# Two-layer mixed-attention model on one core: modulation tiles moved into the layer-norm gaps, bias table and small transfers placed later in the front

### What does this kernel compute?

```python
def run_layer(x, c, mixer, ...):
    sh, sc, g = adaln(c, w_ada_mix_l, b_ada_mix_l)
    h = x * (1 + sc) + sh
    o, state = mixer(split_heads(h @ w_in_l))   # dilated, top-k and differential heads, bias by distance
    x = layer_norm(DN_ALPHA * x + (1 + g) * (o @ w_o_l), ln1_g_l, ln1_b_l)
    sh, sc, g = adaln(c, w_ada_mlp_l, b_ada_mlp_l)
    h = x * (1 + sc) + sh
    f = jnp.square(jax.nn.relu(h @ w_up_l)) @ w_down_l
    x = layer_norm(DN_ALPHA * x + (1 + g) * f, ln2_g_l, ln2_b_l)
    return x, state
```

### Which lines change?

Per layer norm with a gap, four more modulation tiles (`MORE`, `MORE2`) are computed in the gap; they have homes of their own in `big` and `zT` and do not pass through the ring. The turn of the first four is issued after the first two slices of the matmuls that follow, the turn of the second four after the next dense tile. In the front, the bias table's matmuls stand behind the last turn, in a form that fills 128 partitions; the table is stored in two transfers of 128 rows each. The small transfers `first` are issued behind the second group's row copy, and `consts` behind the fourth. Six transposes of the unit matrix stand ahead of the first half of the index queries.

```diff
-GAP2 = [some("mix", l + 1, 20, ADA_T) if l + 1 < DEPTH else [] for l in range(DEPTH)]
+GAP2 = [some("mix", l + 1, 16, 20) if l + 1 < DEPTH else [] for l in range(DEPTH)]
+MORE = [some("mlp", l, 20, ADA_T) for l in range(DEPTH)]
+MORE2 = [some("mix", l + 1, 20, ADA_T) if l + 1 < DEPTH else [] for l in range(DEPTH)]
 def mlp_tiles(l):
     dense = some("up", l, 0, UP_T) + some("down", l, 0, DOWN_T)
-    mix = some("mix", l + 1, 0, 20) if l + 1 < DEPTH else []
-    return dense[:4] + weave(dense[4:8], some("mlp", l, 20, ADA_T)) + weave(dense[8:60], mix) + dense[60:]
+    mix = some("mix", l + 1, 0, 16) if l + 1 < DEPTH else []
+    return dense[:8] + weave(dense[8:60], mix) + dense[60:]
...
+        more = [[x[:, KD * P * m:KD * P * (m + 1)].rearrange("p (k m) -> p k m", k=KD) for m in range(4)]
+                for x in (big[:, 6 * KD * P:], zT[:, :, :].rearrange("p z t -> p (z t)"))]
-        dist_s = nc.dram_tensor("dist_sample", [H, REP, NDIST], F32, kind="Internal").ap()
+        dist_s = nc.dram_tensor("dist_sample", [REP * H, NDIST], F32, kind="Internal").ap()
...
# sync queue, behind the loads of the first four up tiles
+                for t in MORE[l]:
+                    load_more(t, 0)
                 for t in MIXOUT[l][RING:] + GAP[l]:
                     load(t)
...
+                        if MORE2[l] and d in (53, 55, 56, 57):
+                            load_more(MORE2[l][max(0, d - 54)], 1)
# ScalarE
             for dst, src in begin:
                 act.dma_start(dst, src).then_inc(ld_begin, 16)
-            for dst, src in first:
-                act.dma_start(dst, src).then_inc(ld_first, 16)
...
             for g in range(4):
                 ada_out(FIRST[4 * g + 3])
                 if g == 1:
-                    act.wait_ge(zeroed, 2)
-                    for dst, src in consts:
-                        act.dma_start(dst, src).then_inc(ld_const, 16)
-                    act.wait_ge(lam_sum, 1)
-                    act.activation(ls[:], ls[:], ACT.Exp).then_inc(lam_exp, 1)
+                    for dst, src in first:
+                        act.dma_start(dst, src).then_inc(ld_first, 16)
+            act.wait_ge(zeroed, 2)
+            for dst, src in consts:
+                act.dma_start(dst, src).then_inc(ld_const, 16)
+            act.wait_ge(lam_sum, 1)
+            act.activation(ls[:], ls[:], ACT.Exp).then_inc(lam_exp, 1)
             act.wait_ge(dist_sb, 3)
-            act.dma_start(dist_s, bass.AP(distb.tensor, distb.offset,
-                          [list(distb.ap[0]), [0, REP], [1, NDIST]])).then_inc(st_dist, 16)
+            for e in range(STORES):
+                act.dma_start(dist_s[P * e:P * e + P, :], distb).then_inc(st_dist, 16)
...
+                        ada_out((MORE, MORE2)[j][l][3])      # behind the eight hT of the norm
# TensorE
                 if n == 7:
+                    for i in range(6):
+                        pe.transpose(bank[0][:, 0:P], ident[:], ident[:])
                     for m, q in enumerate(INDEX[0]):
                         part_of_queries(m, q, range(KD // 2))
-                if n == 11:
-                    pe.wait_ge(ld_first, N_FIRST)
-                    for c, (u0, u1) in enumerate(DIST):
-                        pe.matmul(dist_ps_at(c), relb[:], big[0:34, u0:u1], start=True, stop=True).then_inc(dist_ps, 1)
             ada_turn(3)
+            pe.wait_ge(rel_again, 1)
+            for c, (u0, u1) in enumerate(DIST):
+                pe.matmul(dist_ps_at(c), relrep[:], big[0:34, u0:u1], start=True, stop=True).then_inc(dist_ps, 1)
...
                 for t in GAP[l]:
                     n = ada_tile(t)
-                if GAP[l]:
-                    ada_turn(n)
+                for t in MORE[l]:
+                    turned = ada_tile(t)
...
                 for k in range(KD):
+                    if k == 2:
+                        ada_turn(n)
                     h_wait(l, 1, k)
# VectorE
             dve.wait_ge(ld_first, N_FIRST)
+            dve.tensor_copy(relrep[:].rearrange("k (r h) -> k r h", h=H),
+                            bass.AP(relb[:].tensor, relb[:].offset, [list(relb[:].ap[0]), [0, P // H], [1, H]])
+                            ).then_inc(rel_again, 1)
...
             ada_add(FIRST[11])
+            ada_add(FIRST[15])
+            dve.drain()
+            first_h(4, 5, 6, 7)
             for c, (u0, u1) in enumerate(DIST):
                 dve.wait_ge(dist_ps, c + 1)
                 dve.tensor_copy(distb[:, u0:u1], dist_ps_at(c)).then_inc(dist_sb, 1)
-            ada_add(FIRST[15])
-            dve.drain()
-            first_h(4, 5, 6, 7)
```

More of the change, by code:

```diff
@@ L127 @@
 STREAM = FIRST + [t for l in range(DEPTH) for t in (*(INDEX[l] if l == 0 else []), *PROJ[l], *RINGED[l], *MIXOUT[l], *GAP[l],
-                                                    *MLP[l][4:], *GAP2[l])]
+                                                    *MORE[l], *MLP[l][4:], *GAP2[l], *MORE2[l])]
 PLACE = {t: n for n, t in enumerate(STREAM)}
+HOUSED = {t: i for l in range(DEPTH) for m in (MORE[l], MORE2[l]) for i, t in enumerate(m)}
+RINGS = [t for n, t in enumerate(STREAM) if t not in HOUSED and not RING <= n < len(FIRST)]
+RING_AT = {t: n for n, t in enumerate(RINGS)}
 DIST0 = L - 1
@@ L134 @@
 REP = 16
+STORES = REP * H // P
 G = 32
@@ L234, in program @@
         onehot = big[0:34, 0:NDIST]
-        distb = big[0:H, 2048:2048 + NDIST]
+        distb = big[:, 2048:2048 + NDIST]
         qs = sb("qs", [P, 2, P])
@@ L284, in program @@
         relb = sb("relb", [34, H])
+        relrep = sb("relrep", [34, P])
         rep = sb("rep", [HI, 2 * HI * NT])
@@ L325, in program @@
         ld_wki = sem("ld_wki")
+        ld_more = [sem(f"ld_more{j}") for j in range(2)]
         ld_late = {i: sem(f"ld_late{i}") for i in HOMED}
@@ L341, in program @@
         dist_sb = sem("dist_sb")
+        rel_again = sem("rel_again")
         sig_exp = sem("sig_exp")
@@ L443, in dist_ps_at @@
         def dist_ps_at(c):
-            p0, (u0, u1) = 32 * (c // 2), DIST[c]
-            return bank[c % 2][p0:p0 + H, 0:u1 - u0]
+            u0, u1 = DIST[c]
+            return bank[(0, 1, 3)[c]][:, 0:u1 - u0]
         def in_bank(m):
@@ L487, in ring_at @@
         def ring_at(t):
-            n = PLACE[t]
-            return n if n < RING else n - len(FIRST) + RING
+            return RING_AT[t]
         def loaded(l, u):
@@ L501, in load @@
                 kind, l, i = t
[L502 to L506, removed]
+                r = ring_at(t)
+                if r >= RING:
+                    sp.wait_ge(tile_used, used(RINGS[r - RING]))
                 sp.dma_start(ring[:, r % RING].rearrange("p k m -> p (k m)"),
@@ L552, in load_c @@
                            (ld_ck, ld_cv)[half][u.s], which)
-            row = REP * NDIST
+            row = NDIST
             def load_bias(n):
@@ L561, in load_bias @@
                     sp.dma_start(sbias[e][at:at + NT, :],
-                                 bass.AP(dist_s.tensor, n * row + NT - 1, [[NDIST - 1, NT], [1, L]])).then_inc(ld_dist, 16)
+                                 bass.AP(dist_s.tensor, n * row + NT - 1, [[H * NDIST - 1, NT], [1, L]])).then_inc(ld_dist, 16)
                 elif n < HA + HB + 2 * HC:
@@ L566, in load_bias @@
                     sp.dma_start(sbias[r // HC][at:at + NT, :],
-                                 bass.AP(dist_s.tensor, (HA + HB + r // 2) * row + NT - 1, [[NDIST - 1, NT], [1, L]])
+                                 bass.AP(dist_s.tensor, (HA + HB + r // 2) * row + NT - 1, [[H * NDIST - 1, NT], [1, L]])
                                  ).then_inc(ld_dist, 16)
@@ L571, in load_bias @@
                     sp.dma_start(pbias[p0:P:P // REP],
-                                 bass.AP(dist_s.tensor, DIST0 - P - p0, [[NDIST - P // REP, REP], [row, H], [1, TP]])
+                                 bass.AP(dist_s.tensor, DIST0 - P - p0, [[H * NDIST - P // REP, REP], [row, H], [1, TP]])
                                  ).then_inc(ld_dist, 16)
@@ L600, in _ @@
                     if l == 0 and n == 3:
-                        sp.wait_ge(st_dist, 16)
+                        sp.wait_ge(st_dist, 16 * STORES)
                     if l == 0 and 0 <= n - 3 < N_DIST // 16:
@@ L676, in _, with load_more @@
                                  ).then_inc(ld_up[m], 16)
+                def load_more(t, j):
+                    kind, at, i = t
+                    sp.dma_start(more[j][HOUSED[t]].rearrange("p k m -> p (k m)"), a["tiles"][at * TILES + AT[kind] + i]
+                                 ).then_inc(ld_more[j], 16)
+                for t in MORE[l]:
+                    load_more(t, 0)
                 for t in MIXOUT[l][RING:] + GAP[l]:
@@ L1096, in ada_tile @@
                     tile = ahead[m]
+                elif t in HOUSED:
+                    j = 0 if t[0] == "mlp" else 1
+                    pe.wait_ge(ld_more[j], 64 * t[1] + 64 if j == 0 else 64 * t[1])
+                    tile = more[j][HOUSED[t]]
```

(13 more changed lines are left out.)

### What did one profiled run look like?

How to read it: one execution, slowest core, us unless ns; L and a number is a source line. 1 busy time by engine, 2 the same in 40 slices (tenths; PEclk the granted TensorE clock), 3 DMA queues, 4 the chain that set the end, 5 groups by cost and what they waited for, 6 DMA issues and landing times.

```text
span 1386.0 us, 23151 instructions
## 1 busy us (share of the span) xinstructions
PE 1300.4 (94%) x8038; PEld 809.5 (58%) x8038; DVE 496.0 (36%) x1444; ACT 258.4 (19%) x647; POOL 59.6 (4%) x265
## 2 busy tenths in 40 slices
PE   5988899988999999999999999999899999999998
PEld 2544356644566666666666444665456667767775
DVE  1102458876664111011112056777756411101113
ACT  0111124422213110000003212443220311100001
POOL 1000000000001000000001000000000100000000
PEclk9999899998999999999999999999899999999999
DMA  9989989999943768877863687999994366676663
GB/s 350 226 277 260 274 292 370 329 333 347 300 167 111 277 232 299 314 272 262 331 222 138 205 292 276 332 331 349 349 349 173 129 244 212 221 284 212 212 212 137
DMA packets 189646, 363.83 MB, mean 262 GB/s; under 512 B 22928, under 2 KB 140440, under 8 KB 187866
## 3 DMA queue, kind: packets, MB, share of 16 engines
q1 hardware_dynamic: 155040, 345.62, 72.4%
q10 hardware_dynamic: 34490, 16.74, 5.0%
HBM read 354.20 MB, written 58.40 MB: 298 GB/s over the span
## 4 chain that ended last, share of the span: by engine, by line
PE 76%; DVE 9%; DMA 6%; DVEq 3%; issue 2%; ACT 2%; SPq 2%; ACTq 0%
PE psf L1085 22%; PE psf L1524 19%; DMA ring<-in_tiles 5%; PE psf L1386 4%; PE psf L1436 4%; PE psf L1321 3%; PE psf L1277 3%; PE psf L1507 3%; PE psf L1102 2%; PE psf L1397 2%; PE psf L1132 1%; PE psf L1351 1%; PE psf L1164 1%; DVE ranks L1708 1%; DVEq L1711 1%
## 5 line engine op out<-in xcount | busy, mean ns | idle before, releaser
L1085 PE MATMUL psf<-hT,ring 128*128 128x320 f32 x1184 | 328.8, 437 | 3.5 <-DMA ring<-in_tiles 3.2
L1085 PEld LDWEIGHTS psf<-hT,ring 128*128 128x128 f32 x1184 | 224.0, 191 | 111.2 <-issue 15.9
L1524 PE MATMUL psf<-big,ring 128*128 128x320 f32 x1024 | 278.9, 433 | 4.1 <-DVE big L1981 2.1
L1524 PEld LDWEIGHTS psf<-big,ring 128*128 128x128 f32 x1024 | 193.5, 190 | 90.4 <-issue 5.5
L1981 DVE TENSOR_TENSOR big<-sq 128x320 f32<-128x320 f32 x64 | 31.5, 492 | 248.8 <-ACT sq L1054 248.5
L1622 DVE TENSOR_SCALAR rstd<-psf,adaT 128x256 f32<-128x256 f32 x32 | 15.4, 482 | 250.1 <-PE psf L1524 234.9
L1012 ACT ACTIVATE sq<-xT 128x320 f32<-128x320 f32 x32 | 15.0, 470 | 321.5 <-DVE xT L1626 321.5
L1386 PE MATMUL psf<-oT,ring 128*128 128x320 f32 x256 | 71.6, 435 | 2.2 <-DVE oT L1844 1.0
L1054 ACT ACTIVATE sq<-psf 128x320 f32<-128x320 f32 x64 | 28.0, 437 | 238.9 <-PE psf L1085 224.6
L1277 PE MATMUL psf<-big,qs 128*32 128x512 f32 x512 | 66.7, 616 | 3.7 <-ACT zT L858 2.2
L1321 PE MATMUL psf<-big,ptbuf 128*32 128x128 f32 x2048 | 65.9, 283 | 0.1
(11 more groups left out here) (212 smaller groups left out, 1303.3 us busy)
## 6 DMA issues: line engine op xcount, KB each, us to landing
ring<-in_tiles SPq DMA_DIRECT2D x266, 512.0 KB, 4.7
big<-in_cache_a SPq DMA_DIRECT2D x64, 768.0 KB, 7.2
out_cache_a<-in_cache_a SPq DMA_DIRECT2D x64, 768.0 KB, 6.2
big<-in_pool_bk SPq DMA_DIRECT2D x128, 192.0 KB, 5.3
big<-in_pool_bv SPq DMA_DIRECT2D x128, 192.0 KB, 6.9
big<-in_pool_cv SPq DMA_DIRECT2D x192, 64.0 KB, 5.4
big<-in_pool_ck SPq DMA_DIRECT2D x128, 64.0 KB, 4.5
big<-in_pool_ck ACTq DMA_DIRECT2D x128, 64.0 KB, 5.3
```

The lines of the kernel that those rows point to most:

```text
L1085: ins = pe.matmul(ps[:, 0:T], ring[:, s, k, :], rhs[:, k, :], start=k == 0, stop=k == KD - 1)
L1524: ins = pe.matmul(bank[6 + m % 2][:, 0:T], ring[:, s, k, :], uT[:, KD * q + k, :], start=q + k == 0, stop=q == 3 and k == KD - 1)
```

### How fast was the old version?

| | |
|---|---|
| time, median of 3 (lowest, highest) | 1382.94 us (1381.61, 1387.33) |
| profiled execution: time / span | 1387.83 us / 1386.0 us |
| granted TensorE clock, mean | 0.978 |
| busy: TensorE matmul / VectorE / ScalarE / GpSimd | 94% / 36% / 19% / 4% |
| DMA | 363.83 MB, mean 262 GB/s |
| chain of waits, shares | PE 76%, DVE 9%, DMA 6% |

### What did the forecast say?

The prediction took TensorE, busy 94% of the span, to bound the kernel. Its terms, 4.8 + 1.5 + 2.0 - 2.0 = 6.3 us, plus about 1 us for a better clock, gave 1375.5 us, range 1369.5 to 1381.

### Faster or slower?

Faster: a run takes 1.0% less time than it did.

| | before | after |
|---|---|---|
| time, median (lowest, highest) | 1383.23 us (1381.61, 1387.33) | 1370.25 us (1368.08, 1371.81) |
| ratio, 95% interval | | 0.9899 (0.9877 to 0.9921) |
| profiled execution: time / span | 1387.83 / 1386.0 us | 1369.47 / 1367.7 us |
| granted clock, mean | 0.978 | 0.982 |

The ratio says 14.0 us faster, between 10.9 and 17.0 us (0.0101, 0.0079 and 0.0123 of 1383.23). The profiled execution of before was the slowest of its runs, so the two spans lie further apart, 18.3 us, than the medians do.

A forecast was written before the change was run, and what follows sets the result against it.

The forecast's parts named there:

- about 1 us for a better clock after the first gap: Dense matmuls behind the first layer-norm gap: a better TensorE clock there saves about 1 us.
- minus 2 us in the front: Front: an earlier start is partly waited away because the DMA engines behind it are full; 2 us taken off the gain.
- bias table out of the way: Front: the bias-table matmuls leave the stretch at 39 us for the hole ahead of 45.87; gain 1.5 us.
- two stretches of queries back to about 8.7 us: Front: filled holes restore the clock of two 32-matmul stretches taking 10.24 and 10.30 us; 2 of 3 us counted.
- an early start waited away at the ring behind the front: Behind the front: DMA engines are full, share 1.01, so an earlier start is partly lost; minus 2 us.
- the clock term: Front: the two query stretches run at a better clock once the holes ahead are mostly filled; gain 2.0 us.
- the tiles, forecast at three times 2.06 us less a turn of 0.44, 4.8 us: Three layer-norm gaps: each takes 2.06 us of tiles from dense stretches and adds one turn; 1.6 us each, 4.8 in all.
- The feared stop: Front near 40 us: VectorE waits for late small transfers, TensorE stands still 8 us or more; about 1387 us, slower 0.06.

The follow-up runs named there:

- the gaps' part alone: The kernel before with the further modulation tiles in the three gaps and the front as before: 1374.03 us, ratio 0.9932 against the kernel before.
- the front's part alone: The whole change with the modulation tiles put back where they were and the front's changes kept: 1381.29 us, ratio 0.9974 against the kernel before.

### Why the prediction fell short

The prediction had the direction right, but took the change for 7.4 us (1375.5 against 1382.94; its terms add up to 7.3) where the ratio says 14.0. Which work moves where, and which holes it fills, was right in the gaps and at the bias table. Three terms of its sum were mis-sized, and the earlier start of the front moved nothing.

- **Main cause of the outcome: more work in the three layer-norm gaps.** With the gaps' part alone the kernel is 9.4 us faster (ratio 0.9932, 0.9912 to 0.9952), two thirds of the whole. Each gap computes eight modulation tiles instead of four and stays as long as it was (5.53 and 5.54 us). That gains twice: tiles leave the dense stretches, and the clock behind the gaps stays up.
- **The step that failed: "about 1 us for a better clock after the first gap".** In the kernel before, the 9 us behind two of the three gaps are granted 0.81 and 0.82 of the full clock, worth 0.19 and 0.18 of 9 us, 3.3 us together; with the tiles in the gaps all three are at 1.00. That the idle time is the cause was shown by filling it with ten transposes that nobody reads, no tile moved: all three stretches went to 1.00, and the kernel took 5.3 us less (ratio 0.9962, 0.9941 to 0.9983). The rows that the prediction went by show the clock of the front and of 14 us behind it, not that behind each gap. The 0.81 is a mix: the first 3 us behind the first gap (424.2 to 427.2) were granted 0.50 to 0.53, and from 428.2 us on it was 1.00. The Trainium skill ("TensorE: Matmul & The Clock Gate", section "What's actually happening") says that TensorE's clock has only two levels, half and full. The trace agrees with it.
- **The second failed term: minus 2 us in the front.** The front was forecast at 1.5 (bias table out of the way) + 2.0 (two stretches of queries back to about 8.7 us) - 2.0 (an early start waited away at the ring behind the front). The table did go into the hole ahead of the second stretch, and the clock term was too small: both stretches take 8.88 us instead of 10.24 and 10.30, 2.8 us together. The ring waits behind the front did not grow: up to 190 us TensorE waits 10.7 us for ring tiles before and 10.0 after. The waiting came inside the front instead, 4.8 us of tile waits against 3.1, and it still ends 5.1 us sooner (50.92 against 56.00). In the time its gain is known only loosely: 3.6 us with the front's part alone (0.4 to 6.9), or 4.6 us as the whole (0.9899) less the gaps alone (0.9932).
- **The third: the tiles, forecast at three times 2.06 us less a turn of 0.44, 4.8 us.** In layer 1's dense stretch, with the clock behind the gap at 1.00 both times, four tiles less one turn were worth 1.95 us (287.72 us with transposes in the gap, 285.77 after the change), not 1.62. In layer 0's, eight tiles were worth about 5.1 us, not 4.1: it took 297.15 and 297.40 us with the tiles woven in and the clock behind the gap at 1.00, and 291.5 to 292.2 with them in the gaps, ring waits of 0.30 and 0.66 against at most 0.55 us included. Two turns, 0.88 us, go into the stretch that follows. That makes about 6.2 us, an estimate from these rows. Why a woven tile costs more than the same tile in the gap was not settled.
- **Small transfers later, and the six transposes: neither alone moved the end of the front.** With seven small transfers issued later, ScalarE reached its first exponential sooner and the first matmul started 3.5 us sooner. With them put back at the start, and the transposes kept, the front ended at 50.65 us; with the early start but without the transposes, the first half of the queries took 10.57 us instead of 8.88, the wait for tiles behind it fell from 1.68 to 0.19 us, and the front ended at 50.86. The times, 1.9 us more (ratio 0.9913, 0.9887 to 0.9938) and 1.9 us less (0.9885, 0.9858 to 0.9911), cannot be told from the whole change's. So in these executions each of the two is waited away where the other stands; a kernel without both was not run.
- **The feared stop did not come.** VectorE did wait for the small transfers until 32.11 us, but the modulation row that it needed next was turned only at 34.29, so it cost nothing.

As the rows have it now, the gaps make 6.2 (tiles) + 3.3 (clock) = 9.5 us, where 9.4 was measured (6.6 to 12.2); with the 3.6 us of the front's part alone that is 13.1 against 14.0 (10.9 to 17.0).

What stays open:

- The clock falls in other places too, and not alike in each execution (in layer 0's attention two stretches of 10 us were at 0.74 and 0.71 before, at 0.66 and 0.66 after). Over whole runs, the mean granted clock rose from 0.9799 (14 runs) to 0.9832 (9) with transposes in the gaps, but only from 0.9804 (17) to 0.9810 (6) with the tiles there and the front as before. So the 3.3 us hold for the profiled stretches; how much of them the average run gets was not settled.
- In the profiled pair TensorE waited 2.6 us for ring tiles in layer 0's dense stretch before and not at all after. But with the front's part alone, which weaves those tiles as before, it was 0.3 us, and with the gaps' part alone 0.6; so no gain is put down to these waits.
- Why the runs with the front's part alone scatter over 17 us was not settled either.

### What carries over to other kernels?

Price a hole of the busiest engine by its length and by the clock of the stretch behind it, at every place where it occurs; here two holes of 1.5 us cost 1.7 us each a second time. Filling such a hole with useful work gained twice here, and filling it with idle transposes showed cheaply how much of the gain is clock. In a front that waits for tiles, a faster start or a better clock can be waited away, as here: look for the transfer that ends the next wait before counting it. Where two measures can stand in for each other, leaving out one at a time does not show what the pair is worth.

### What did the runs show of the hardware?

- Ten transposes that nobody reads, 1.26 us in each of three gaps, made a 1385.63 us kernel 5.3 us faster.
- Behind a gap with idle times of 0.70 and about 1.48 us the clock fell to 0.81 and 0.82 over 9 us in two of three places in one execution, and stayed at 1.00 behind the middle one. In the run with the front's part alone, whose gaps are idle for 0.70 and 1.27 to 1.38 us, it was 1.00 behind the first and 0.80 and 0.81 behind the others: about the same idle time does not cost clock each time. With the gaps filled it was 1.00 in 18 of 18 places of six executions.
- Issuing a transfer held ScalarE for 0.25 to 0.69 us in the kernel before, so seven of them delayed its first exponential by 3.6 us.
- The same seven small transfers also held up the tile loads, which SyncE issues: with them issued in the first 6 us, TensorE got its fifth modulation tile at 16.04 to 16.36 us in five executions, and at 11.97 to 12.48 us in the three that issue them later.
